# A norm's factor moved behind the first query, key and value products

**Profiler page.** How to read it: one execution, slowest core, us unless ns; L and a number is a source line. 1 busy time by engine, 2 the same in 40 slices (tenths; PEclk the granted TensorE clock), 3 DMA queues, 4 the chain that set the end, 5 groups by cost and what they waited for, 6 DMA issues and landing times.

```text
span 1063.1 us, 18798 instructions
## 1 busy us (share of the span) xinstructions
PE 1053.2 (99%) x6074; PEld 902.0 (85%) x6074; DVE 819.1 (77%) x1458; ACT 674.2 (63%) x1271; POOL 39.2 (4%) x71
## 2 busy tenths in 40 slices
PE   9999999999999999999999999999999999999997
PEld 8979888888888888888888888999678888888886
DVE  6777998888754678877998888798779748766665
ACT  6667565555865866667565555887887757544553
POOL 0010000000010002220000000000010000000000
PEclk9999999999999999999999999999999999999999
DMA  9463666566466565543666566365212545655541
GB/s 336 136 222 130 214 202 214 180 196 198 126 232 203 173 217 162 175 158 98 214 203 215 179 191 203 104 206 169 80 60 94 184 140 156 232 187 195 184 152 40
DMA packets 51524, 185.04 MB, mean 174 GB/s; under 512 B 5872, under 2 KB 6384, under 8 KB 51472
## 3 DMA queue, kind: packets, MB, share of 16 engines
q1 hardware_dynamic: 49248, 178.28, 51.3%
q0 software_dynamic: 1504, 5.44, 1.6%
q10 hardware_dynamic: 720, 0.64, 0.2%
HBM read 183.29 MB, written 1.05 MB: 173 GB/s over the span
## 4 chain that ended last, share of the span: by engine, by line
PE 96%; DVE 3%; ACT 0%; issue 0%; DVEq 0%; POOL 0%; ACTq 0%; POOLq 0%
PE ps L267 32%; PE ps L201 23%; PE ps L199 12%; PE ps L173 6%; PE ps L175 6%; PE ps L174 6%; PE ps L210 2%; PE ps L1828 1%; PE ps L819 1%; PE ps L803 1%; PE ps L1133 1%; DVE arena L882 1%; PE ps L217 1%; PE ps L790 1%; PE ps L1839 1%; PE ps L452 1%
## 5 line engine op out<-in xcount | busy, mean ns | idle before, releaser
L156 DVE TENSOR_TENSOR w_lo<-raw,w_hi 128x1024 fp32r<-128x1024 f32 x336 | 409.9, 1228 | 64.2 <-ACT w_hi L151 60.1
L151 ACT ACTIVATE w_hi<-raw 128x1024 fp32r<-128x1024 f32 x336 | 351.0, 1054 | 62.7 <-PE ps L267 39.4
L201 PE MATMUL ps<-both,w_hi 128*128 128x512 f32 x1064 | 345.0, 395 | 0.0
L267 PE MATMUL ps<-w_hi,both 128*128 128x512 f32 x992 | 291.3, 394 | 0.5 <-DVE both L2305 0.3
L199 PEld LDWEIGHTS ps<-both,w_lo 128*128 128x128 f32 x1064 | 199.9, 188 | 46.4
L267 PEld LDWEIGHTS ps<-w_hi,both 128*128 128x128 f32 x992 | 183.5, 188 | 36.8 <-issue 1.4
L199 PE MATMUL ps<-both,w_lo 128*128 128x256 f32 x1064 | 209.0, 278 | 0.0
L201 PEld LDWEIGHTS ps<-both,w_hi 128*128 128x128 f32 x1064 | 167.0, 189 | 2.5
L267 PE MATMUL ps<-w_lo,both 128*128 128x512 f32 x496 | 157.1, 390 | 0.0
L267 PEld LDWEIGHTS ps<-w_lo,both 128*128 128x128 f32 x496 | 93.1, 188 | 20.1
L658 ACT ACTIVATE arena<-arena 128x256 f32<-128x256 f32 x44 | 18.4, 419 | 96.7 <-DVE arena L689 96.7
(11 more groups left out here) (229 smaller groups left out, 1214.1 us busy)
## 6 DMA issues: line engine op xcount, KB each, us to landing
raw<-in_w SPq DMA_DIRECT2D x336, 512.0 KB, 3.7
row<-in_rows POOLq DMA_DIRECT2D x7, 512.0 KB, 4.1
x<-in_x SPq DMA_DIRECT2D x2, 512.0 KB, 4.3
out<-x SPq DMA_DIRECT2D x4, 256.0 KB, 2.0
misc<-in_misc POOLq DMA_DIRECT2D x1, 512.0 KB, 5.9
arena<-in_ws POOLq DMA_DIRECT2D x1, 512.0 KB, 10.1
tab<-in_tables POOLq DMA_DIRECT2D x1, 320.0 KB, 4.4
tab<-in_tables POOLq DMA_DIRECT2D x1, 256.0 KB, 4.7
```

The source lines that it names most:

```text
L151: act.activation(w_hi[:, s, :], raw[:, s, :], ACT.Copy).then_inc(hi_done, 1)
L156: dve.tensor_tensor(w_lo[:, s, :], raw[:, s, :], w_hi[:, s, :].bitcast(F32), ALU.subtract).then_inc(lo_done, 1)
L201: mm = pe.matmul(ps[:, bank, :].rearrange("p (h t) -> p h t", h=2), w_hi[:, s, tile(k)], both[:, :, k, :], start=k == 0, stop=k == KT - 1)
L267: mm = pe.matmul(ps[:, 2 * tt + c, :], a[:, slot, t], b[:, s, c * 512:(c + 1) * 512], start=f, stop=z)
```

**Old kernel.**

- median time: 1064.66 us
- the profiled execution's own time: 1064.95 us
- its span in the trace: 1063.1 us
- TensorE busy (matmul): 1053.2 us, 99%
- VectorE busy: 819.1 us, 77%
- ScalarE busy: 674.2 us, 63%
- chain that ended last: PE 96%, DVE 3%
- TensorE busy, 0 to 8 us: 6.67 us
- TensorE busy, 8 to 16 us: 7.14 us
- VectorE, ScalarE busy, 16 to 24 us: 6.88 us, 5.76 us

**Reference program.**

```python
def rms_norm(x, g):
    xf = x.astype(jnp.float32)
    y = xf * lax.rsqrt(jnp.mean(xf * xf, axis=-1, keepdims=True) + EPS)
    return (y * g.astype(jnp.float32)).astype(x.dtype)

h = rms_norm(x, norm_mix_pre[0])
qkv = h @ w_qkv + b_qkv            # 1024 x (1024 + 256 + 256)
q, k, v = jnp.split(qkv, [Q_DIM, Q_DIM + KV_DIM], axis=-1)
scores = jnp.einsum("bnqgrd,bnkgd->bngrqk", qb, kb) * (HEAD_DIM ** -0.5)   # then softmax, values, w_o
```

**Change tried.** The factor 1/rms is no longer applied before the products. TensorE transposes the raw `x` tile by tile against the plain identity. The halves are made from it with the gain. The factors of the 256 tokens are brought into a row that is the same on every partition (`ROW`), by a product of the broadcast inverse column with the identity and a copy. VectorE multiplies each key or query result by `ROW` into a double buffer, and ScalarE then adds the bias (scaled beforehand by VectorE) and scales. For the values the factor is a per-partition scalar in the instruction that adds the bias. Units 0 and 1 do their high passes first and their low passes behind; the square of the second token tile is made after the third weight split. The numbers of warming products go from 10 and 2 to 12 and 6, and the second group stands behind the transposes.

```diff
--- before.py
+++ after.py
@@ -39,7 +39,7 @@
 
 
 
-WARM_FIRST, WARM = 10, 2
+WARM_FIRST, WARM = 12, 6
 HELD = 4
 UNIT = 1024
 
@@ -296,38 +296,49 @@
         for _ in range(products):
             pe.matmul(ps[:, bank, 0:P], pad[:, 0, 0:P], pad[:, 0, 0:P], start=True, stop=True)
 
-    DIAGONAL = cut(0, TT, P)
-
-    def first_act(act):
-
-        act.wait_ge(pad_ready, 2)
-        for tt in range(TT):
-            act.wait_ge(x_loaded[tt], 16)
-            act.activation(junk, x[:, tt, :], ACT.Square, accum_out=st[:, 8 + tt:9 + tt]).then_inc(first.sum, 1)
-            if tt == 0:
-                act.dma_start(cols[:, C_BQK:], cols_in[:, C_BQK:]).then_inc(cols_loaded, 16)
-            act.wait_ge(first.sum, tt + 1)
-            act.activation(st[:, 12 + tt:13 + tt], st[:, 8 + tt:9 + tt], ACT.Sqrt, bias=EPS_COL,
-                           scale=1.0 / D).then_inc(first.root, 1)
-
-    def first_dve(dve):
-
-        dve.wait_ge(ident_loaded, 16)
+    def first_square(act, tt):
+
+        act.wait_ge(x_loaded[tt], 16)
+        act.activation(junk, x[:, tt, :], ACT.Square, accum_out=st[:, 8 + tt:9 + tt]).then_inc(first.sum, 1)
+        if tt == 0:
+            act.dma_start(cols[:, C_BQK:], cols_in[:, C_BQK:]).then_inc(cols_loaded, 16)
+            act.wait_ge(pad_ready, 2)
+        act.wait_ge(first.sum, tt + 1)
+        act.activation(st[:, 12 + tt:13 + tt], st[:, 8 + tt:9 + tt], ACT.Sqrt, bias=EPS_COL,
+                       scale=1.0 / D).then_inc(first.root, 1)
+
+    def first_inverse(dve):
+
         for tt in range(TT):
             dve.wait_ge(first.root, tt + 1)
             dve.reciprocal(st[:, 14 + tt:15 + tt], st[:, 12 + tt:13 + tt]).then_inc(first.inv, 1)
-            dve.wait_ge(first.inv, tt + 1)
-            dve.tensor_scalar(DIAGONAL[:, tt, :], ident, st[:, 14 + tt:15 + tt], None, ALU.mult).then_inc(first.scaled, 1)
 
     def first_pe(pe):
 
+        pe.wait_ge(ident_loaded, 16)
         for tt in range(TT):
             pe.wait_ge(x_loaded[tt], 16)
-            pe.wait_ge(first.scaled, tt + 1)
             for k in range(KT):
-                mm = pe.matmul(turned(k)[:, tile(tt)], x[:, tt, tile(k)], DIAGONAL[:, tt, :], start=True, stop=True)
+                mm = pe.transpose(turned(k)[:, tile(tt)], x[:, tt, tile(k)], ident)
                 if tt == TT - 1 and k % 2:
                     mm.then_inc(first.turned, 1)
+        keep_warm(pe, WARM, FIRST_BANK, pad_ready, 1)
+
+    FIRST_BANK = 3
+
+    def first_row_pe(pe):
+
+        pe.wait_ge(first.inv, TT)
+        for tt in range(TT):
+            mm = pe.matmul(ps[:, FIRST_BANK, tile(tt)], st[:, 14 + tt:15 + tt].to_broadcast([P, P]), ident,
+                           start=True, stop=True)
+        mm.then_inc(first.scaled, 1)
+
+    def first_row_dve(dve):
+
+        dve.wait_ge(first.scaled, 1)
+        dve.tensor_copy(ROW, ps[:, FIRST_BANK, 0:SEQ]).then_inc(first.scaled, 1)
+        dve.wait_ge(first.scaled, 2)
 
     def norm_squares(act, q, view, done, c0, scratch=junk):
 
@@ -732,29 +743,60 @@
     def qk_bank(j):
         return 4 + j % 4 if j else 0
 
-    def qk1_pe(pe, j, pre=None):
+    def qk1_pe(pe, j):
         if j >= 4:
-            pe.wait_ge(at1.qk, j - 3)
-        features(pe, N_QKV1 + j, ps[:, qk_bank(j), 0:SEQ], pre=pre)
+            pe.wait_ge(at1.scaled, 2 * KVT + j - 3)
+        features(pe, N_QKV1 + j, ps[:, qk_bank(j), 0:SEQ])
+
+    def qk1_high_pe(pe, j):
+
+        pe.wait_ge(hi_done, N_QKV1 + j + 1)
+        for k in range(KT):
+            pe.wait_ge(first.lo, k + 1)
+            for half in (a_hi, a_lo):
+                pe.matmul(ps[:, qk_bank(j), 0:SEQ], w_hi[:, (N_QKV1 + j) % RING, tile(k)], half[:, k, :],
+                          start=k == 0 and half is a_hi, stop=False)
 
     def v1_pe(pe, h):
-        pe.wait_ge(at1.qk, QKT - 2)
+        pe.wait_ge(at1.scaled, 2 * KVT + QKT - 2)
         tokens(pe, N_QKV1 + QKT + h, [ps[:, 6, 0:256], ps[:, 7, 0:256]], 4 * h, 4, 256)
 
+    B_SCALED = st[:, 72:72 + QKT]
+    A_SUM = cut(13312, 2, SEQ)
+
+    def qk1_scale(j):
+
+        t = j - 1 - j // (1 + REP)
+        return 1.0 if j % (1 + REP) == 0 else cols[:, C_Q + t:C_Q + t + 1]
+
+    def bias_dve(dve):
+
+        for g in range(KVT):
+            j = g * (1 + REP)
+            dve.tensor_copy(B_SCALED[:, j:j + 1], cols[:, C_BQK + j:C_BQK + j + 1]).then_inc(at1.scaled, 1)
+            dve.tensor_tensor(B_SCALED[:, j + 1:j + 1 + REP], cols[:, C_BQK + j + 1:C_BQK + j + 1 + REP],
+                              cols[:, C_Q + REP * g:C_Q + REP * g + REP], ALU.mult).then_inc(at1.scaled, 1)
+
     def qk1_dve(dve, j):
 
         dve.wait_ge(unit_used, N_QKV1 + j + 1)
+        if j >= 2:
+            dve.wait_ge(at1.qk, j - 1)
+        dve.tensor_tensor(A_SUM[:, j % 2, :], ps[:, qk_bank(j), 0:SEQ], ROW, ALU.mult).then_inc(at1.scaled, 1)
+
+    def qk1_act(act, j):
+
+        act.wait_ge(at1.scaled, 2 * KVT + j + 1)
         is_k, g = j % (1 + REP) == 0, j // (1 + REP)
         dst = A_K[:, g, :] if is_k else A_Q[:, j - 1 - g, :]
-        t = j - 1 - g
-        dve.tensor_scalar(dst, ps[:, qk_bank(j), 0:SEQ], cols[:, C_BQK + j:C_BQK + j + 1],
-                          1.0 if is_k else cols[:, C_Q + t:C_Q + t + 1], ALU.add, ALU.mult).then_inc(at1.qk, 1)
+        act.activation(dst, A_SUM[:, j % 2, :], ACT.Identity, bias=B_SCALED[:, j:j + 1],
+                       scale=qk1_scale(j)).then_inc(at1.qk, 1)
 
     def v1_dve(dve):
         dve.wait_ge(unit_used, N_QKV1 + QKT + 2)
         for tt in range(TT):
-            dve.tensor_tensor(A_V[:, tt, :], ps[:, 6 + tt, 0:256], misc[:, M_BV:M_BV + 256],
-                              ALU.add).then_inc(at1.v, 1)
+            dve.scalar_tensor_tensor(A_V[:, tt, :], ps[:, 6 + tt, 0:256], st[:, 14 + tt:15 + tt],
+                                     misc[:, M_BV:M_BV + 256], ALU.mult, ALU.add).then_inc(at1.v, 1)
 
 
 
@@ -768,9 +810,9 @@
             off += P * len(keys)
         return seen, at, off
 
-    def attn_sems(name):
-
-        return signals(name, "qk v scores biased stat exp den norm0 norm1 turned copied out hi lo")
+    def attn_sems(name, more=""):
+
+        return signals(name, "qk v scores biased stat exp den norm0 norm1 turned copied out hi lo" + more)
 
     AttnPe = namedtuple("AttnPe", "scores turn values")
     AttnAct = namedtuple("AttnAct", "exponentials copy high")
@@ -952,8 +994,13 @@
             pe.wait_ge(at1.qk, (3, 5, 8, 10)[g])
             at.scores(g, r)
 
-        for j in range(4):
-            qk1_pe(pe, j, None if j else Pre(first.lo, 0))
+        for j in range(2):
+            qk1_high_pe(pe, j)
+        for j in range(2):
+            low_pe(pe, N_QKV1 + j, qk_bank(j))
+        qk1_pe(pe, 2)
+        first_row_pe(pe)
+        qk1_pe(pe, 3)
         scores(0, 0)
         qk1_pe(pe, 4)
         scores(0, 2)
@@ -1015,15 +1062,25 @@
             for h in heads:
                 at.copy(h)
 
-        hi_to(act, N_QKV1 + 8)
+        for j in range(3):
+            qk1_act(act, j)
+            hi_to(act, N_QKV1 + j + 6)
         act.preload_act_table(ACT.Exp)
+        qk1_act(act, 3)
         hi_to(act, N_QKV1 + 9)
+        qk1_act(act, 4)
         at.exponentials(0, [0, 1])
         halves(-1)
+        qk1_act(act, 5)
         at.exponentials(0, [2, 3])
+        qk1_act(act, 6)
         halves(0)
-        at.exponentials(1)
+        at.exponentials(1, [0, 1])
+        qk1_act(act, 7)
+        at.exponentials(1, [2, 3])
+        qk1_act(act, 8)
         halves(3)
+        qk1_act(act, 9)
         at.exponentials(2, [0])
         copies(0, 1)
         at.exponentials(2, [1])
@@ -1056,9 +1113,11 @@
             at.divide(g)
             attn_normalise(dve, at1, True, g, 1, at1.norm1)
 
-        for j in range(3):
-            lo_to(dve, N_QKV1 + j + 5)
-            qk1_dve(dve, j)
+        qk1_dve(dve, 0)
+        qk1_dve(dve, 1)
+        lo_to(dve, N_QKV1 + 4)
+        qk1_dve(dve, 2)
+        lo_to(dve, N_QKV1 + 7)
         dve.wait_ge(early_loaded, 32)
         at.biased(0, [0, 1])
         qk1_dve(dve, 3)
@@ -2335,7 +2394,7 @@
                for n, (begins, power) in enumerate(((N_FFN0, 0), (N_SGV, 1), (N_FFN1, 0), (N_MIX, 1), (N_MLP, 0), (UNITS, 2)))]
     ffn = [ffn_sems("ffn0"), ffn_sems("ffn1")]
     f_row = {ffn[0]: 1, ffn[1]: 3}
-    at1, at2 = attn_sems("attn1"), attn_sems("attn2")
+    at1, at2 = attn_sems("attn1", " scaled"), attn_sems("attn2")
     x_rows, out_rows = (v.rearrange("(t p) d -> p t d", p=P) for v in (x_in, out))
 
     with nc.Block() as block:
@@ -2399,13 +2458,16 @@
             act.dma_start(ident, tables_in[:, T_ID:T_ID + P]).then_inc(ident_loaded, 16)
             act.dma_start(cols[:, 0:C_BQK], cols_in[:, 0:C_BQK]).then_inc(gains_loaded, 16)
             act.preload_act_table(ACT.Sqrt)
-            first_act(act)
+            first_square(act, 0)
+            act.wait_ge(gains_loaded, 16)
+            halves_act(act, first, 0, tiles=range(4))
             hi_to(act, 0)
-            act.wait_ge(gains_loaded, 16)
```

(15 more changed lines are left out.)

**Predicted.** TensorE was taken to set the time, early delays reaching the end nearly one to one. First scores 1.6 us later gave 1064.66 + 1.6, about 1066.3 us, range 1064.0 to 1068.4.

**After the run.** About level: a run takes 0.19% more time than it did.

The changed kernel takes 1066.77 us in the median, against 1064.68 us for the kernel before on the same chip; the ratio is 1.0019 with a 95% interval of 1.0012 to 1.0026. It is slower by about 2.1 us. Its undisturbed runs spread from 1065.89 to 1067.33 us, those of before only from 1064.58 to 1064.97; one execution of 1155.39 us, at a mean granted clock of 0.851, stands outside the comparison.

What follows compares the result with a forecast made beforehand.

Steps and rivals of the forecast that it cites:

- The early start: Kernel start: transposes near 6.6 us, halves 8.2, unit 0's high passes 10.8, unit 2's end 20.3; 0.3 us won.
- The price of a transpose: First transposes of x: about 2.2 us at 140 ns per load, against 3.83 us for sixteen fp32 diagonal products.
- The serial chain ahead of the first scores: Behind unit 2: row product, copy, multiply, three scalings, two splits, 4.9 us in series; scores near 25.2 us, 1.6 later.
- The later scalings: ScalarE's seven scalings after the first three: go into idle time, given no cost.
- The risk: Later scalings on ScalarE: some risk of another wait at the third group's scores, given no size.
- The total: Whole kernel: 1064.66 + 1.6, about 1066.3 us; within 0.2% at 0.56, slower by more at 0.34.
- The strongest counter-case: Kernel start: early transposes and halves let unit 2 end by 18 us with little stall behind; about 1063.5 us.

**Why the prediction was right in its time and wrong in one step.**

The forecast was 1066.3 us with a range of 1064.0 to 1068.4, most likely within 0.2%. Measured: 1066.77 us, and 1066.97 us in a second comparison. Two executions of the changed kernel were traced, one of 1065.96 us (the first trace) and one of 1067.29 us (the second, 0.3 us above its median).

The main cause of the slowdown is ScalarE's fixed order of work. The scaling of keys and queries (their bias and scale) moved from VectorE to ScalarE, and there it stands in one stream with the weight splits (the rounding of a weight unit to its high half). This costs at two places: 1.0 us of waiting ahead of the first scores, since splits stand between the scalings, and 0.95 us ahead of the attention's first transposes, since three splits stand behind a scaling that is not ready. With the splits moved at both places, and nothing else changed, the kernel took 1064.77 us, against 1066.97 us for the changed kernel and 1064.74 us for the one before. With that order the deferral of the norm's factor costs about what it wins (ratio to before 0.9999, interval 0.999 to 1.0009).

Point by point:

- *The early start.* The forecast had transposes from 6.6 us in place of the diagonal products from 6.87, the halves from 8.2 us, unit 0's high passes from 10.8 and unit 2's end at 20.3. The second trace had 6.61, 8.08, 10.64 and 20.13 us. This step was right. The first trace shows 5.46, 6.81, 9.38 and 18.86; a run-to-run shift of 1.3 us was not foreseen. It would fit what the Trainium skill says in "TensorE: Matmul & The Clock Gate", Part 1 ("What's actually happening"): that TensorE starts at 1.2 GHz and rises to 2.4 GHz after activity, and that the moment is "run-variable". The traces agree in their loads, 333 ns and then 190 ns, at a moment that differs between executions. They do not agree in the granted clock, which reads 1.00 over both.
- *The price of a transpose.* The estimate was 2.2 us for sixteen, from loads of 140 ns one behind the other; they took 1.75 us in the first trace and 1.86 in the second, from the first one's start to the next product's, since one load begins before the last is through (the first trace has sixteen loads of 140 ns begun within 1.7 us). As busy time that is 1.91 us, against 3.83 us for the diagonal products, which left two records each where a transpose left one. In its Terms the same page of the Trainium skill calls fp32 in transpose mode 4 times faster; measured here it is 2.0 times (3.83 over 1.91), loads included.
- *The serial chain ahead of the first scores.* Forecast 4.9 us from unit 2's end to the first scores; measured 5.00 us in both traces of the changed kernel, with TensorE waiting 1.52 us of it. With the first three scalings in a row it was 4.01 us. The forecast start was 25.2 us, the second trace has 25.13, and before it was 23.64. This step, 1.5 to 1.6 us of delay, was right in its mechanism and its size.
- *The later scalings.* This is the step that failed: "ScalarE's seven later scalings go into idle time; I give them nothing". They do find idle time, but the order hands it on: ScalarE sat 1.99 us idle ahead of the ninth scaling with three splits behind it, VectorE waited 1.62 us for the first of them, and TensorE reached the attention's transposes 0.95 us later than its own work demands (31.50 us behind the row product, the small product that spreads the factors, and 30.55 us with two splits moved ahead of that scaling). The risk had been placed at the third group's scores; there no wait for ScalarE came. In the second trace the two delays make the whole, 1.5 + 0.95 = 2.4 us, and its span is 2.4 us above before.
- *The total.* The median came out at +2.1 us, not at +1.6, and it is that close by some luck. The missing 0.95 us was in part made up by starts earlier than forecast: with twelve warming products unit 2 ended at 18.86 to 20.13 us in five traces, where 20.3 was forecast.
- *The strongest counter-case* asked for unit 2's end by 18 us with little wait behind it. Even with 7 warming products the end came at 18.52 us, the wait stayed 1.5 us, and the kernel took 1065.76 us, still above the kernel before.

Left open is what sets the moment at which TensorE's loads become fast. No run with both reorderings and 7 warming products was made; if the separate gains add, an estimate is 1064.77 less 1.2, about 1063.6 us. Two more waits of the changed kernel were only read from the program and the traces: 0.5 us ahead of the first scores, left when the scalings stand in a row, since VectorE splits a weight unit between its second and third multiply; and the wait for the tenth scaling ahead of the attention's transposes, which need only the multiply before it.

**What to carry to other kernels.**

When work moves to another engine that has idle time, the idle time is not the test; the place in that engine's stream is. Ask for each moved instruction what it waits for, and what stands behind it that somebody else needs sooner. Here two splits ahead of one scaling, and three scalings ahead of three splits, were worth 2.2 us together, the whole of the loss. When two waits lie one behind the other, a fix of the first alone can show little (0.4 us of 1.0 here): before it is dropped, look whether the next wait has grown by what it won.

**What the runs showed of the hardware that was not expected.**

The same program, with the same warming products from 1.33 us on, had put 24 warming matmul records behind it by 5.46 us in one execution and by 6.61 us in another, with warming weight loads of 192 ns (median) in the one and 333 ns in the other; the granted clock in the profile was 1.00, the 2.4 GHz level, over both stretches. The kernel before had the slow loads as well (287 to 338 ns, up to 6.4 us) in its one trace. Its times spread over 0.4 us in one comparison and 0.6 in the other, while the changed kernel, whose first useful work stands right behind these products, spread over 1.4 and 1.2 us; in the kernel before that work waits for VectorE's scaled identity at 6.87 us, behind x, its square and the root. The true transposes' loads had a median of 140 or 141 ns in every trace (the longest single one 230), also at 4.74 us in the run with 7 warming products, where the warming loads ahead of them still took up to 338 ns.

A plain fp32 product of 128x128 by 128x128 left two records each of load and product (32 for sixteen, each load 192 to 205 ns), a true transpose of the same size one (16 for sixteen, most loads 138 to 144 ns). Start to start a record took 0.11 to 0.12 us in both, so the time is halved with the number of records.
